# Expert token lists scattered to memory in the routing loop, gates stored beside the activations

## What was changed

In the routing loop the places are counted for each tile, two tiles behind, and GpSimd scatters the token numbers into a list in memory, 1120 entries for each expert, which was filled with spare row numbers. The gates are written into 32 extra columns behind each of the four quarters of a row of `hn` (rows are 1152 numbers wide instead of 1024), after the last tile, in four transfers. In the expert stage an item's list is loaded by five small transfers of SyncE and the gates are copied from a column of the gathered rows; `prepare`, `pick` and `addresses` are gone. A gather now waits until the item before has been transposed out of `x0`, and `gather(n + 1)` gets its addresses at block 1 of the iteration instead of block 4.

```diff
# route, GpSimd
+            def scatter(t):
+                pool.wait_ge(placed, t + 1)
+                for k in range(TOPK):
+                    pool.indirect_dma_start(R["list"], bass.IndirectOffsetOnAxis(at_i[:, t, k:k + 1], 0), tok[:, t, :], None
+                                            ).then_inc(listed, 16)
...
+                if t >= 3:
+                    scatter(t - 3)
+            scatter(NT - 3)
+            scatter(NT - 2)
+            scatter(NT - 1)
+            pool.wait_ge(listed, 16 * TOPK * NT)
# route, SyncE
+            sp.wait_ge(gated, 1)
+            of_gates = R["hn"][0:SEQ].rearrange("(t p) (j c) -> p t j c", p=P, j=GROUPS)
+            for j in range(GROUPS):
+                sp.dma_start(of_gates[:, :, j, QUARTER:], lg[:]).then_inc(gates_out, 16)
+            sp.wait_ge(gates_out, 16 * GROUPS)
# route, TensorE
+            def count(t):
+                hold(pe, took_r, t + 1, passed)
+                nc.tensor.matmul(pP[:], C["before"][:], took_b[:], start=True, stop=True)
+                nc.tensor.matmul(pC[:], C["ones_b"][:], took_b[:], start=True, stop=True).then_inc(posd, 1)
...
-            for t in range(NT):
-                for j in range(t):
-                    nc.tensor.matmul(pP[:, t, :], C["ones_b"][:], took_b[:, j, :], start=(j == 0), stop=False)
-                last = nc.tensor.matmul(pP[:, t, :], C["before"][:], took_b[:, t, :], start=(t == 0), stop=True)
-            last.then_inc(posd, 1)
# route, VectorE
+            def places(t, S):
+                hold(dve, posd, t + 1, passed)
+                S.mark(V.tensor_tensor(at[:], pP[:], base[:], ALU.add))
+                S.wait(dve)
+                S.mark(V.tensor_tensor(at_k[:], hot[:], B(at[:].unsqueeze(1), [P, TOPK, NE]), ALU.mult))
+                S.mark(V.tensor_tensor(base[:], pC[:], base[:], ALU.add))
+                S.wait(dve)
+                S.mark(V.tensor_reduce(at_f[:], at_k[:], AX_X, ALU.add))
+                hold(dve, S.sem, S.base + S.n, passed)
+                V.tensor_copy(at_i[:, bass.ds(t, 1), :], at_f[:].unsqueeze(1)).then_inc(placed, 1)
...
-            S.mark(V.tensor_copy(W.facts[:, :, :, 3], lg[:]))
...
-            S.mark(V.tensor_copy(W.facts[:, :, :, 5], rest))
# experts, SyncE
+            def load_idx(at):
+                sp.dma_start(idx_next[:, 0:1], R["list"][bass.ds(at, P), :]).then_inc(idx_in, 16)
+                for j in range(GROUPS):
+                    sp.dma_start(rest_row[REST * j:REST * j + REST], R["list"][P:, :][bass.ds(at, REST), :]
+                                 ).then_inc(idx_in, 16)
...
                 for p in range(UNITS):
+                    if p == UNITS - 1:
+                        idx_free(n + 2)
+                        load_idx(sp.value_load(one(W.tab[0:1, bass.ds(n + 2, 1), 3:4]), min_val=0, max_val=NE * SPAN - CAP))
# experts, GpSimd
-            def gather(i):
-                hold(pool, idx_ready, i + 1, passed)
+            def gather(i, turned):
+                if turned is not None:
+                    hold(pool, filled, turned, passed)
+                    hold(pool, gate_read, i, passed)
+                hold(pool, idx_kept, i + 1, passed)
# experts, TensorE
-                    if p == 0:
-                        pick(n + 1, fill_pick(n))
# experts, VectorE
+            def keep_idx(i):
+                hold(dve, idx_in, IDX * i + IDX, passed)
+                V.scalar_tensor_tensor(idx_next[:, 1:2], rest_row[:], float(GROUPS), W.group[:], ALU.mult, ALU.add)
...
+            def keep_gates(i):
+                e = expert(dve, i)
+                for b, x in enumerate((x0, x1)):
+                    hold(dve, gathered[b], 16 * i + 16, passed)
...
                     if p == 1:
+                        keep_idx(n + 1)
...
-                    if p == 4:
-                        addresses(n + 1, S, fill_pick(n))
+                    if p == 9:
+                        keep_gates(n + 1)
...
-                    if p == 6:
-                        prepare(n + 2, range(0, NT // 2))
-                    if p == 8:
-                        prepare(n + 2, range(NT // 2, NT))
```

More of the change, by code:

```diff
@@ L70 @@
 BIAS_ROWS = 3 * NE
+SPAN = CAP * (MORE + 1)
+WITH_GATES = QUARTER + NE
 B1C, B2C = 2 * DFF // NT, D // NT
@@ L1246, in route @@
         hnT = M.sb("r_hnT", [P, KT, P])
+        base, at, at_k = M.sb("r_base", [P, NE]), M.sb("r_at", [P, NE]), M.sb("r_atk", [P, TOPK, NE])
+        at_f, at_i = M.sb("r_atf", [P, TOPK]), M.sb("r_ati", [P, NT, TOPK], I32)
+        tok_f, tok = M.sb("r_tokf", [P, NT]), M.sb("r_tok", [P, NT, 1], I32)
+        spare = M.sb("r_spare", [P, CAP], I32)
+        over, row = M.sb("r_over", [P, GROUPS]), M.sb("r_row", [P, 1])
         lg_t, top_t, top_i = M.sb("r_lgt", [P, NE]), M.sb("r_top", [P, 8]), M.sb("r_topi", [P, 8], U32)
@@ L1249, in route @@
         lg = M.sb("r_lg", [P, NT, NE])
-        took, took_b = M.sb("r_took", [P, NT, NE]), M.sb("r_tookb", [P, NT, NE], BF16)
+        took, took_b = M.sb("r_took", [P, NT, NE]), M.sb("r_tookb", [P, NE], BF16)
         ss, rec, rstd = M.sb("r_ss", [P, 1]), M.sb("r_rec", [P, 1]), M.sb("r_rstd", [P, 1])
@@ L1267, in route @@
         zero, z_out, own, e_in, e_out, took_r, posd = s("z"), s("zout"), s("own"), s("ein"), s("eout"), s("took"), s("pos")
-        passed, known, w_rounded, w_split = s("passed"), s("known"), s("whi"), s("wlo")
+        passed, known, w_rounded, w_split = s("passed"), s("tok"), s("whi"), s("wlo")
+        spared, spares_out, placed, listed, gated, gates_out = (s(x) for x in ("spare", "spout", "place", "list", "gate", "gout"))
         b_in, b_own, b_split = s("bin"), s("bown"), s("bsplit")
@@ L1293, in _ @@
             sp.wait_ge(zero, 1)
-            for d in (R["acc"], R["hn"]):
-                for i in range(DUMP // P):
-                    sp.dma_start(d[SEQ + i * P:SEQ + (i + 1) * P, :], zeros).then_inc(z_out, 16)
+            quarters = lambda x: x.rearrange("p (j c) -> p j c", j=GROUPS)
+            for i in range(DUMP // P):
+                rows = slice(SEQ + i * P, SEQ + (i + 1) * P)
+                sp.dma_start(R["acc"][rows, :], zeros).then_inc(z_out, 16)
+                of_x = quarters(R["hn"][rows, :])
+                sp.dma_start(of_x[:, :, 0:QUARTER], quarters(zeros)).then_inc(z_out, 16)
+                sp.dma_start(of_x[:, :, QUARTER:], quarters(zeros[:, 0:GROUPS * NE])).then_inc(z_out, 16)
+            sp.wait_ge(spared, 1)
+            HALF = NE * SPAN // CAP // 2
+            sp.dma_start(R["list"].rearrange("(p b r) c -> p b (r c)", p=HALF, b=2),
+                         spare[0:HALF].unsqueeze(1).to_broadcast([HALF, 2, CAP])
+                         ).then_inc(spares_out, 16)
             for t in range(1, NT):
@@ L1321, in _ @@
             stage(0, 1)
[L1322 to L1325, removed]
+            def scatter(t):
[3 more added lines that the diff above has]
+                                            ).then_inc(listed, 16)
+            pool.wait_ge(known, 1)
+            for t in range(1, NT):
                 for h in range(2):
@@ L1381, in _, with tile @@
             pe.wait_ge(rld, 48)
-            with pe.Fori(1, NT) as t:
+            def tile(t, counted):
                 products(t, (0, 1, 2, 3))
+                if counted:
+                    count(t - 2)
                 turn(t - 1)
@@ L1387, in _ @@
                 products(t, (6, 7))
+            tile(1, False)
+            with pe.Fori(2, NT) as t:
+                tile(t, True)
             turn(NT - 1)
+            count(NT - 2)
             router(NT - 1)
-            pe.wait_ge(took_r, 1)
-            for j in range(NT):
-                nc.tensor.matmul(pC[:], C["ones_b"][:], took_b[:, j, :], start=(j == 0), stop=(j == NT - 1))
-            for t in range(NT):
-                for j in range(t):
-                    nc.tensor.matmul(pP[:, t, :], C["ones_b"][:], took_b[:, j, :], start=(j == 0), stop=False)
-                last = nc.tensor.matmul(pP[:, t, :], C["before"][:], took_b[:, t, :], start=(t == 0), stop=True)
-            last.then_inc(posd, 1)
+            count(NT - 1)
         @block.scalar
@@ L1478, in top @@
                                        AX_X, ALU.add))
+                hold(dve, S.sem, S.base + S.n, passed)
+                V.tensor_copy(took_b[:].unsqueeze(1), took[:, bass.ds(t, 1), :]).then_inc(took_r, 1)
+            def places(t, S):
[6 more added lines that the diff above has]
+                S.mark(V.tensor_reduce(at_f[:], at_k[:], AX_X, ALU.add))
+                hold(dve, S.sem, S.base + S.n, passed)
+                V.tensor_copy(at_i[:, bass.ds(t, 1), :], at_f[:].unsqueeze(1)).then_inc(placed, 1)
             def bias(t):
@@ L1503, in _ @@
             V.memset(W.bias[BIAS_ROWS:], 0.0)
+            V.tensor_scalar(spare[:], C["iota"][:], float(SEQ), None, ALU.add).then_inc(spared, 1)
+            S.mark(V.tensor_scalar(tok_f[:], C["iota_t"][:], float(P), None, ALU.mult))
```

(117 more changed lines are left out.)

138 lines of the change are left out of this document (35 added, 103 removed).

## The program it belongs to

```python
def moe_ffn(h, router_w, router_b, w1, b1, w2, b2):     # 1024 tokens, D = 1024, 32 experts, top 4
    logits = (xt @ router_w + router_b)
    top_val, top_idx = lax.top_k(logits, TOP_K)
    gate = jax.nn.softmax(top_val, axis=-1)
    ...
    # each expert works on the tokens that chose it
    hcat = xt[tok] @ w1[e] + b1[e]
    a = jnp.minimum(hcat[:, :D_FF], 7.0); up = jnp.clip(hcat[:, D_FF:], -7.0, 7.0)
    y = (((up + 1.0) * a * sigmoid(1.702 * a)) @ w2[e] + b2[e]) * gate
    # and y is added to the rows of its tokens
```

## Where the time went without the edit

| what | before |
|---|---|
| median time of 3 runs | 2575.59 us |
| profiled execution: time / span | 2570.76 us / 2568.6 us |
| PE, DVE, ACT, POOL busy | 89%, 73%, 55%, 14% |
| 1150 to 1200 us: PE, DVE busy; DMA share | 46.61 us, 47.81 us; 0.96 |
| 1500 to 1550 us: PE, DVE busy; DMA share | 49.57 us, 38.07 us; 0.79 |
| queue of the acc and hn stores of routing | 2304 packets, 8.39 MB, 0.8% of 16 engines' span |
| bias piece of 32 KB, issue to landing | 1.8 us |
| weight block of 1 MB, issue to landing | 7.7 us |

### Profiler output for the unedited kernel

How to read it: one execution, slowest core, us unless ns; L and a number is a source line. 1 busy time by engine, 2 the same in 40 slices (tenths; PEclk the granted TensorE clock), 3 DMA queues, 4 the chain that set the end, 5 groups by cost and what they waited for, 6 DMA issues and landing times. The chain is left out here.

```text
span 2568.6 us, 40423 instructions
## 1 busy us (share of the span) xinstructions
PE 2284.0 (89%) x12695; PEld 1589.2 (62%) x12696; DVE 1882.7 (73%) x3383; ACT 1404.1 (55%) x1766; POOL 363.1 (14%) x260
## 2 busy tenths in 40 slices
PE   6996888688698986999999999999999999999993
PEld 4665555355455773577666667677667666667662
DVE  3324666677776656889878778889889887778883
ACT  3231444455555212667666666667767665556662
POOL 3110000000000311022112112112212111111210
PEclk9998999899899997999999999999999999999996
DMA  3001000000000644599878878879888877877974
GB/s 135 25 17 39 6 5 5 16 2 1 2 1 3 250 153 150 213 330 351 325 273 288 310 258 297 320 298 347 310 306 343 320 281 242 294 280 282 329 288 160
DMA packets 109763, 504.40 MB, mean 196 GB/s; under 512 B 12036, under 2 KB 21439, under 8 KB 75903
## 3 DMA queue, kind: packets, MB, share of 16 engines
q1 hardware_dynamic: 91358, 451.26, 45.8%
q0 software_dynamic: 16032, 43.92, 7.2%
q10 hardware_dynamic: 2304, 8.39, 0.8%
HBM read 467.22 MB, written 36.31 MB: 196 GB/s over the span
## 5 line engine op out<-in xcount | busy, mean ns | idle before, releaser
L1992 DVE TENSOR_TENSOR e_lo<-raw,e_hi 128x2048 fp32r<-128x2048 f32 x396 | 903.8, 2289 | 222.0 <-ACT e_hi L1913 220.7
L1913 ACT CAST e_hi<-raw 128x2048 fp32r<-128x2048 f32 x396 | 754.0, 1908 | 292.6 <-PE e_pU L1789 131.4
L1782 PE MATMUL e_pU<-e_hi,e_xhi 128*128 128x512 f32 x1056 | 313.0, 419 | 0.6 <-issue 0.6
L1782 PE MATMUL e_pU<-e_hi,e_xlo 128*128 128x512 f32 x1056 | 288.1, 395 | 0.0
L1789 PE MATMUL e_pU<-e_lo,e_xhi 128*128 128x512 f32 x1056 | 285.4, 393 | 0.0
L1782 PEld LDWEIGHTS e_pU<-e_hi,e_xhi 128*128 128x128 f32 x1056 | 185.7, 191 | 113.2 <-issue 63.4
L1782 PEld LDWEIGHTS e_pU<-e_hi,e_xlo 128*128 128x128 f32 x1056 | 201.7, 191 | 45.4
L1789 PEld LDWEIGHTS e_pU<-e_lo,e_xhi 128*128 128x128 f32 x1056 | 200.3, 190 | 43.2
L1725 POOL DMA_INDIRECT acc<-e_y,e_idx x33 | 62.4, 1890 | 917.6 <-ACT e_y L1936 917.6
L1782 PE MATMUL e_pD<-e_hi,e_hhi 128*128 128x512 f32 x528 | 159.1, 423 | 1.5 <-DVE e_hlo L1998 1.5
L1782 PE MATMUL e_pD<-e_hi,e_hlo 128*128 128x512 f32 x528 | 143.5, 394 | 0.0
(11 more groups left out here) (382 smaller groups left out, 3757.7 us busy)
## 6 DMA issues: line engine op xcount, KB each, us to landing
raw<-in_moe_w SPq DMA_DIRECT2D x396, 1024.0 KB, 7.7
x_t<-in_x SPq DMA_DIRECT2D x8, 512.0 KB, 3.3
raw<-in_w_out SPq DMA_DIRECT2D x8, 512.0 KB, 5.3
r_x<-in_x SPq DMA_DIRECT2D x8, 512.0 KB, 4.7
acc<-r_h ACTq DMA_DIRECT2D x8, 512.0 KB, 5.4
hn<-r_hn ACTq DMA_DIRECT2D x8, 512.0 KB, 4.4
f_h<-acc SPq DMA_DIRECT2D x8, 512.0 KB, 8.1
out<-f_o SPq DMA_DIRECT2D x8, 512.0 KB, 4.3
```

Source lines behind the costliest of these rows:

```text
L1782: last = T.matmul(bank(out, b), a[:, k, :], hi[sl][:, c0 + 512 * b:c0 + 512 * b + 512], start=first and a is a_hi and (k, c0) == steps[0], ...
L1913: nc.scalar.copy(hi[sl][:], raw[r][:]).then_inc(hi_ready, 1)
L1992: V.tensor_tensor(lo[sl][:], raw[r][:], hi[sl][:].bitcast(F32), ALU.subtract).then_inc(lo_ready, 1)
```

## Measured

Slower: a run takes 8.2% more time than it did.

The changed kernel takes 2787.61 us (median of 4 runs, 2783.6 to 2791.1), the kernel before 2574.45 us (median of 4 runs beside it). The ratio is 1.0824, with a 95% interval from 1.0806 to 1.0843: 213 us slower. The profiled execution after has a span of 2788.9 us, that of before 2568.6 us.

A forecast was written before the change was run, and what follows sets the result against it. TensorE was taken to set the expert stage's pace for items over 128 tokens, with TensorE, VectorE and weight loads close together for smaller ones. Terms: -26 + 5 + 2 + 9 = -10 us, giving 2565 us, 8 times in 10 between 2544 and 2588 us.

The forecast's parts named there:

- crowded items will pay: Expert stage: five transfers of 4-byte pieces and 12% wider gathered rows per item, estimated to cost 5 us.
- +9 us net: Between the stages: the gate store's 18 us, with routing ending later and the first gather 3 us sooner after the barrier.
- 2 us for the routing loop: Routing loop: two small matmuls and five VectorE operations more per tile, mostly in VectorE's idle time, costing 2 us.
- the gate store: Between the stages: waits for all gates, 4096 pieces of 128 bytes, bounded by 37 us and taken as 18 us.
- the gain of the loop: Expert stage: TensorE saves 12 us of picks and 14 us of waiting, sum -26 us.
- the pick: Expert stage: one pick per item gone from TensorE, counted as 0.4 us each, 12 us over 31 items.
- the low part of h: Expert stage: TensorE waits 32.7 us for it behind VectorE's one-hot operations; 14 us taken as given back.
- The way in which I let it end slower: Gate store takes 37 us (+28 instead of +9), crowded items return most loop gain: about 2590 us; chance of slower 0.25.

## Review

### Why the prediction was wrong

The main cause of the measured 213 us: in the changed kernel SyncE, which issues every weight block, waits at block 11 of each item for a gather, and loads the next token list there before it goes on. GpSimd starts that gather only when the scatter of earlier results has landed, and the results need the weights. The wait closes a ring. Its turns, from scatter to scatter, take 49 us on average where they took 40, and 56 us where they took 52. With the list loaded and used at a later block, and the gates copied later too, the same kernel takes 2558.4 us, 229 us less. With the gates late but the list at its place it takes 2777.2 us, so the list's wait and what stands behind it carry 219 us.

The loss can be built up from the kernel before. The wait alone, added there, costs 73 us; a register load and five small transfers behind it add 82 us (2731.7 us). The changed kernel takes 56 us more than that, while its times from scatter to next gather are 61 us longer in sum (513 instead of 452 us); why they are is open.

Point by point:

- Wrong, and the step that failed: for the five list transfers and the wider gathered rows the prediction put "crowded items will pay; I estimate 5 us". I priced them as traffic. Traffic was not the trouble: the data rate fell from 300 to 264 GB/s, and with the same transfers and rows at later blocks the kernel was 15.5 us faster than before. What cost was the wait in front of them, in the program of the engine that feeds the weights, and the 2.6 us that SyncE spends on them when the whole kernel is waiting. The wait is in the diff, and I put it at nothing, without a reason. The timeline before showed a gather starting at 1188.52 us, 14.3 us after the scatter of 1174.26 us, and that order was enough to see that the wait would be long.
- Not foreseen: TensorE's granted clock falls in these pauses. After one of 8.7 us it was 0.50, and two groups of products took 3.70 instead of 2.28 us. If each of 27 such pauses from 1050 to 2500 us costs as much, this makes about 40 us, an estimate.
- Not foreseen: copying the gates out of the gathered rows makes VectorE wait for the same gather at block 9. Behind SyncE's wait it is hidden (10 us when taken away alone); with the list moved it costs 84 us.
- Too high: "+9 us net" between the stages, beside 2 us for the routing loop. Together only 2 us came (first product at 994.07 instead of 992.14 us). From the first tile's top 4 to the last tile's, routing took 95.3 instead of 92.8 us, about as forecast; from there to the first product it was 29.6 us instead of 30.9, 1 us less instead of 9 more. The mis-sized term is the gate store, for which I took 18 us from 143 ns a packet. That price was measured on stores with packets of about 3.6 KB. In the 10 us from 966 us, 4160 packets of this queue took 34.9% of 16 engines, 55.8 us, or 13.4 ns each; the store was over within about 5 us. The rows of its window:

```profile
DMA packets 4384, 0.53 MB, mean 53 GB/s; under 512 B 4384, under 2 KB 4384, under 8 KB 4384
...
q1 hardware_dynamic: 4160, 0.52, 34.9%
```

- Borne out in size only with the waits out of the way: the gain of the loop, forecast as 26 us less 5 us. In the kernel with list and gates later it is 1557.4 us from the first product to the end, 19 us less than the 1576.5 us before, and the whole kernel is 15.5 us faster (ratio 0.9941, 0.9922 to 0.9961). I counted 12 us for the pick (the small products that looked up the tokens) on TensorE and 14 us for the low part of h. The wait for the low part of h fell by more, from 32.7 to 5.6 us, while that for the low part of x rose from 4.8 to 16.2 us. The pick's 12 us were not measured by themselves.
- The way in which I let it end slower (a gate store of 37 us, and small items, crowded with weight loads, giving the gain back) was not the one that happened.

### What to carry to other kernels

Before putting a wait into the program of the engine that feeds the others, follow what it waits for back to its start; if that start depends on the feed itself, the wait closes a ring, and no iteration can be shorter than the ring (49 us on average where it had been 40), with each small instruction behind the wait in it. Waits for the same event hide each other: taking one away (10 us here) or adding one (nothing here) says little until the other is gone as well. The cure was not less work but a later place: at block 2 the queue still shows 166.7 us of waiting for gathers, and the kernel is faster than before. Judge a wait by the length of the turn, not by the sum in the queue.

### What the runs showed of the hardware that was not expected

Small transfers were cheap as traffic: 4160 packets, most of 128 bytes, took 13.4 ns of a DMA engine each, and a list piece of 128 numbers of 4 bytes landed 1.9 us after its issue (median, 1400 to 2400 us). Their price was the issue: 0.35 us and 1.73 us for four.

A scatter instruction of GpSimd took over 5 us in 12 items of the changed kernel and in none before. In all 12 it ran beside three subtractions in a row on VectorE (6.69 us in all, from 1192.71 and from 1243.97 us in two of them), and in no other item did it. Where the run was shorter it took at most 3 us in this kernel, and in the kernel before with the wait added, beside two (4.49 us from 1234.44 us), it took 2.99 us. But three in a row are not enough: with only the gates copied later, five scatters beside three subtractions took 3.1 us, and there the three took 6.84 to 6.86 us. The Trainium skill, "SBUF — State Buffer", section "SBUF: two separate sides", says that VectorE and GpSimd share a pair of ports as an exclusive lock, and that an operation of VectorE with two SBUF inputs holds it against one of GpSimd that reads SBUF. The traces fit that, and no run here tested it.
